# Shifted copies of a depthwise convolution moved from SyncE's queue to ScalarE's, taps one chunk later, zero rows stored from GpSimd's queue

### What does this kernel compute?

```python
def conv_mixer(x, past, w_in, b_in, w_dw, b_dw, g_ln, b_ln, w_out):
    h = x @ w_in + b_in
    u = h[..., :D_CONV] * jax.nn.sigmoid(h[..., D_CONV:])
    if past is None:
        buf = jnp.pad(u, ((0, 0), (CONV_WIDTH - 1, 0), (0, 0)))
    else:
        buf = jnp.concatenate([past.astype(u.dtype), u], axis=1)
    conv = lax.conv_general_dilated(buf, w_dw[:, None, :].astype(u.dtype), window_strides=(1,), padding='VALID',
                                    dimension_numbers=('NWC', 'WIO', 'NWC'), feature_group_count=D_CONV) + b_dw
    y = jax.nn.silu(layer_norm(conv, g_ln, b_ln)) @ w_out
    return y, buf[:, -(CONV_WIDTH - 1):, :]
```

### What was edited?

ScalarE's queue issues shifts 0 and 1 of each chunk (for the last chunk, shifts 1 and 3, SyncE's queue shift 0), behind its sigmoid; SyncE's queue issues weight loads as their places come free. TensorE does the taps of chunk m-2 behind the product of chunk m, and VectorE follows that order. The zero row is a quarter as long, lies elsewhere in SBUF, and is read four times over by each store; all stores but one are issued by GpSimd's queue behind its last copies, with a semaphore of their own that GpSimd and ScalarE wait for at the attention layer.

```diff
-    zrow = place("zrow", A0 + 4 * ACTV + 1024, [P, D])
+    zrow_at = (LIM - KB) // 32 * 32
+    assert zrow_at >= max(cv.at, ff.at)
+    zrow = place("zrow", zrow_at, [P, D // 4])
...
@@ SyncE
-        for u in range(2, RAW):
+        for u in range(2, U_GU):
             load(u)
-        for m in range(DC):
-            shift_rows(sp, m, (0, 1), u4_ready)
-            if RAW + m < U_GU:
-                load(RAW + m)
+        shift_rows(sp, DC - 1, (0,), u4_ready)
...
@@ GpSimd
         for m in range(DC):
             shift_rows(pool, m, (2, 3) if m < DC - 1 else (2,), u4_more)
+        to = [rows_in[SLOTS * b:SLOTS * b + SLOTS] for b in range(MAX_JOBS + 1)]
+        to += [rows_out[SLOTS * b:SLOTS * b + SLOTS] for b in range(NEXP + 1, MAX_JOBS + 1)]
+        to += [rows_out[LEAST_OUT:LEAST_OUT + HALF], rows_out[LEAST_OUT + HALF:NEXP * SLOTS], rows_out[NEXP * SLOTS:(NEXP + 1) * SLOTS]]
+        pool.wait_ge(zrow_made, 1)
+        for o in to:
+            n = o.shape[0]
+            pool.dma_start(o.rearrange("p (a n) -> p a n", a=4), zrow[0:n].unsqueeze(1).broadcast_to([n, 4, D // 4])).then_inc(zeroed, 16)
+        pool.wait_ge(zeroed, ZERO_STORES * 16)
+        pool.wait_ge(y_st, 16)
         pool.wait_ge(unit_used, U_MIN)
...
@@ ScalarE
-        def clear_rows(i):
-
-            if i == 0:
-                act.wait_ge(zrow_made, 1)
-            to = [rows_in[SLOTS * b:SLOTS * b + SLOTS] for b in range(MAX_JOBS + 1)]
-            to += [rows_out[SLOTS * b:SLOTS * b + SLOTS] for b in range(NEXP + 1, MAX_JOBS + 1)]
-            to += [rows_out[0:SLOTS], rows_out[LEAST_OUT:LEAST_OUT + HALF], rows_out[LEAST_OUT + HALF:NEXP * SLOTS], rows_out[NEXP * SLOTS:(NEXP + 1) * SLOTS]]
-            for o in to[i::5]:
-                act.dma_start(o, zrow[0:o.shape[0]]).then_inc(y_st, 16)
...
             nc.scalar.activation(gate[:, m % 2], ps[:, group_bank(G_CIN + m) + 1, 0:T], ACT.Sigmoid,
                                  bias=b_in[:, DC + m:DC + m + 1]).then_inc(gate_ready, 1)
-            if m == DC - 1:
-                shift_rows(act, m, (3,), u4_ready)
-            if m >= 3:
-                clear_rows(m - 3)
+            shift_rows(act, m, (0, 1) if m < DC - 1 else (1, 3), u4_ready)
...
         squares(0, range(DC - 2))
-        act.wait_ge(y_st, ZERO_STORES * 16)
+        act.wait_ge(zrow_made, 1)
+        act.dma_start(rows_out[0:SLOTS].rearrange("p (a n) -> p a n", a=4), zrow[:].unsqueeze(1).broadcast_to([P, 4, D // 4])).then_inc(y_st, 16)
...
         act.wait_ge(unit_used, U_MIN)
+        act.wait_ge(zeroed, ZERO_STORES * 16)
+        act.wait_ge(y_st, 16)
...
@@ VectorE
             if m >= 2:
-                v.wait_ge(tap_w_used, m - 1)
+                add_taps(m - 2)
             every = [P, SHIFTS, TAP_STEPS, GROUP]
             V.tensor_tensor(tap_w[:, m % 2], ident4[:].unsqueeze(1).unsqueeze(1).broadcast_to(every),
                             w4[:, :, m].unsqueeze(3).broadcast_to(every), ALU.mult).then_inc(tap_w_ready, 1)
-            if m >= 1:
-                add_taps(m - 1)
         settle()
         first_mean(0)
+        v.wait_ge(ln_ready, DC - 2)
         distance(0, range(DC - 2))
+        add_taps(6)
         add_taps(7)
...
@@ TensorE
-            if m_ >= 1:
-                taps(m_ - 1)
+            if m_ >= 2:
+                taps(m_ - 2)
             if 3 <= m_ <= 6:
                 pe.wait_ge(ln_ready, m_ - 2)
                 m = sum_up(ln_banks[0][0], work[:, m_ - 3], m_ == 3, m_ == 6)
         m.then_inc(ln_mean, 1)
+        taps(6)
         taps(7)
```

More of the change, by code:

```diff
@@ L538, in build @@
     y_st = sem("y_st")
+    zeroed = sem("zeroed")
     slots_ready = sem("slots_ready")
@@ L975, in _ @@
         pool.wait_ge(rt_act, 6)
-        pool.wait_ge(y_st, ZERO_STORES * 16)
+        pool.wait_ge(y_st, 16)
         pool.wait_ge(slots_ready, 1)
@@ L1279, in y_out @@
             act.wait_ge(unit_used, j * JOB_UNITS + (FIRST_JOBS * JOB_UNITS + U_MOE))
-            act.wait_ge(y_st, j * 16 + ZERO_STORES * 16)
+            act.wait_ge(y_st, j * 16 + 16)
             nc.scalar.activation(y_row[:], ps[:, 4:6, :].rearrange("p b n -> p (b n)"), ACT.Copy).then_inc(m_yc, 1)
@@ L1390, in _ @@
         act.wait_ge(last_pe, 2)
-        act.wait_ge(y_st, n_jobs * 16 + ZERO_STORES * 16)
+        act.wait_ge(y_st, n_jobs * 16 + 16)
         nc.scalar.activation(y_row[:, 0:512], ps[:, 4, :], ACT.Copy).then_inc(last_act, 1)
@@ L2071, in job @@
                 if last and k == 6:
-                    v.wait_ge(y_st, n_jobs * 16 + ZERO_STORES * 16)
+                    v.wait_ge(y_st, n_jobs * 16 + 16)
                     V.tensor_copy(slot_i[:, 1], rows_f).then_inc(last_dve, 1)
@@ L2875 @@
 STORES = 1 + 8 + 4
-ZERO_STORES = MAX_JOBS + 1 + MAX_JOBS - NEXP + 4
+ZERO_STORES = MAX_JOBS + 1 + MAX_JOBS - NEXP + 3
 _INS = ['x_prompt', 'x_sample', 'state_conv', 'cache_ckv', 'cache_krope', 'page_table', 'meta_tokens',
```

### What does the profiler show before the change?

How to read it: one execution, slowest core, us unless ns; L and a number is a source line. 1 busy time by engine, 2 the same in 40 slices (tenths; PEclk the granted TensorE clock), 3 DMA queues, 4 the chain that set the end, 5 groups by cost and what they waited for, 6 DMA issues and landing times.

```text
span 1729.8 us, 27541 instructions
## 1 busy us (share of the span) xinstructions
PE 1607.2 (93%) x10670; PEld 1219.8 (71%) x10670; DVE 998.8 (58%) x1233; ACT 750.9 (43%) x829; POOL 132.7 (8%) x247
## 2 busy tenths in 40 slices
PE   7889999999998999999898989787899999999897
PEld 5667899998975666865355536454688888888685
DVE  5556755446636554573123313231688888888797
ACT  3114543225534222343212312231677777777575
POOL 1320000000020451020000000000000000000300
PEclk9899999999999999989999999898899999999999
DMA  8786455442340441049999999999999999999992
GB/s 233 210 276 171 117 163 152 152 142 83 131 137 6 141 136 56 2 149 386 403 389 403 402 407 400 404 403 382 410 409 366 390 386 365 397 365 377 393 362 109
DMA packets 235132, 465.60 MB, mean 269 GB/s; under 512 B 26613, under 2 KB 124692, under 8 KB 235009
## 3 DMA queue, kind: packets, MB, share of 16 engines
q1 hardware_dynamic: 220318, 429.27, 68.3%
q0 software_dynamic: 8928, 17.55, 3.2%
q10 hardware_dynamic: 5779, 17.31, 2.8%
HBM read 440.86 MB, written 18.76 MB: 266 GB/s over the span
## 4 chain that ended last, share of the span: by engine, by line
PE 75%; DMA 8%; DVE 6%; ACT 4%; SPq 2%; issue 2%; POOL 0%; POOLq 0%; ACTq 0%; DVEq 0%
PE ps L2677 10%; PE ps L2833 8%; PE ps L2834 8%; PE ps L2835 8%; PE ps L2137 7%; PE ps L2139 6%; PE ps L2138 6%; DMA raw<-in_moe_w_gu 4%; PE ps L2670 3%; PE ps L2671 2%; PE ps L2672 2%; DMA raw<-in_moe_w_down 2%; PE ps L2519 2%; PE ps L2482 2%; SPq L774 2%
## 5 line engine op out<-in xcount | busy, mean ns | idle before, releaser
L1988 DVE TENSOR_TENSOR w_lo<-raw,w_hi 128x2048 fp32r<-128x2048 f32 x168 | 383.0, 2291 | 60.0 <-ACT w_hi L1295 59.1
L1295 ACT ACTIVATE w_hi<-raw 128x2048 fp32r<-128x2048 f32 x168 | 322.1, 1919 | 132.8 <-PE ps L2835 117.7
L1994 DVE TENSOR_TENSOR w_lo<-raw,w_hi 128x2048 fp32r<-128x2048 f32 x42 | 96.3, 2292 | 228.5 <-ACT w_hi L1302 228.5
L2137 PE MATMUL ps<-x_hi,w_hi 128*128 128x304 f32 x672 | 208.0, 310 | 2.8 <-DVE x_lo L1540 1.7
L2139 PE MATMUL ps<-x_lo,w_hi 128*128 128x304 f32 x672 | 202.9, 302 | 0.0
L2138 PE MATMUL ps<-x_hi,w_lo 128*128 128x304 f32 x672 | 201.9, 300 | 0.0
L2833 PE MATMUL ps<-w_hi,g_hi 128*128 128x512 f32 x448 | 177.8, 397 | 12.6 <-DVE w_lo L1988 12.5
L2834 PE MATMUL ps<-w_lo,g_hi 128*128 128x512 f32 x448 | 175.8, 393 | 0.0
L2835 PE MATMUL ps<-w_hi,g_lo 128*128 128x512 f32 x448 | 175.8, 392 | 0.0
L1430 DVE TENSOR_TENSOR w_lo<-raw,w_hi 128x2048 fp32r<-128x2048 f32 (+4 forms) x129 | 135.5, 1095 | 66.9 <-ACT w_hi L1030 66.7
L2677 PE MATMUL ps<-raw,g_s 128*32 128x128 f32 (+3 forms) x1920 | 161.9, 379 | 8.5 <-DMA raw<-in_moe_w_gu 8.5
(11 more groups left out here) (462 smaller groups left out, 2494.4 us busy)
## 6 DMA issues: line engine op xcount, KB each, us to landing
raw<-in_moe_w_gu SPq DMA_DIRECT2D x224, 1024.0 KB, 9.5
raw<-in_moe_w_down SPq DMA_DIRECT2D x112, 1024.0 KB, 9.2
raw<-in_ffn_w_gu SPq DMA_DIRECT2D x44, 512.0 KB, 5.0
raw<-in_conv_w_in SPq DMA_DIRECT2D x16, 512.0 KB, 7.7
raw<-in_ffn_w_down SPq DMA_DIRECT2D x16, 512.0 KB, 4.0
kvn<-in_cache_ckv POOLq DMA_DIRECT2D x64, 128.0 KB, 3.4
kvn<-in_cache_ckv SPq DMA_DIRECT2D x64, 128.0 KB, 2.7
rows_in<-zrow ACTq DMA_DIRECT2D x13, 512.0 KB, 4.8
```

What stands on the lines that cost most here:

```text
L1295: nc.scalar.activation(w_hi[:, u % SPLIT], raw[:, u % RAW], ACT.Copy).then_inc(hi_done, 1)
L1988: V.tensor_tensor(w_lo[:, u % SPLIT], raw[:, u % RAW], w_hi[:, u % SPLIT].bitcast(F32), ALU.subtract).then_inc(lo_done, 1)
L1994: V.tensor_tensor(w_lo[:, n % F_SPLIT], first_raw(k), w_hi[:, n % F_SPLIT].bitcast(F32), ALU.subtract).then_inc(lo_done, 1)
L2137: nc.tensor.matmul(out, hi, xh, start=start, stop=False, skip_group_check=True)
```

### How long did it take before?

| | |
|---|---|
| time before, median of 3 | 1729.48 us (1728.28 to 1729.7) |
| profiled execution's own time | 1731.44 us |
| its span | 1729.8 us |
| PE (TensorE) busy | 1607.2 us, 93% |
| DVE (VectorE) busy | 998.8 us, 58% |
| ACT (ScalarE) busy | 750.9 us, 43% |
| POOL (GpSimd) busy | 132.7 us, 8% |
| mean granted TensorE clock | 0.962 of full |

### What was predicted before the run?

The prediction took TensorE waiting for shifted copies as the bound: 37.5 plus products 41.4, taps 20.6, waiting 2.6 and sums about 2 gave 104, last taps at 115 instead of 131; gain about 17, predicted 1713 us, range 1707 to 1720.

### Faster or slower?

Run time stayed within half a per cent, down by 0.35%.

With the change the kernel takes 1723.83 us (median of 13 runs, 1721.65 to 1726.63), beside 1729.18 us for the kernel before on the same chips: a ratio of 0.9965, 95% interval 0.9955 to 0.9975, about 6 us less. Forecast were 1713 us and at best 1707.

A forecast was written before the change was run, and what follows sets the result against it.

The forecast's parts named there:

- all three as savings: Convolution mixer: copies no longer behind weight loads, stores no longer stretching issues, copies given about 17 us to land.
- TensorE was held by the copies, not by its own work: Convolution mixer up to about 137 us: work needs some 75 us after 37.5, yet last taps block starts at 131.2.
- The stretched issues of SyncE's queue were on the path: SyncE's queue, 8 copies a chunk: 5.8 us at first, 10 beside ScalarE's zero-row stores; the change removes this stretch.
- a third saving: Each chunk's copies get two products and a taps block, about 17 us, to land.
- Copies that no longer stand behind weight loads are a saving: SyncE's queue: copies issued between weight loads cost time on TensorE's path, which the change removes; no separate size given.
- 2.6 us of waiting: TensorE's wait for the first copies, a term in the sum putting the last input product's end at 104 us.
- ScalarE's loop keeps up, so TensorE sets the pace: Convolution mixer chunks: ScalarE's issues, split, VectorE's remainder and products loop in 10.4 us, just under TensorE's step of 10.7.
- The last copies leave about 1 us behind the last product: Last chunk: copies go out about 1 us after the last input product, forecast to end at 104 us.
- They then take 9.7 us to their taps, as before: Last chunk: 9.7 us from copies to taps, so the last taps block starts at 115 us instead of 131.
- charged them 0.5 us: Zero stores beside the dense layers' weights, with DMA busy 47%: a cost of about 0.5 us.
- The last taps block falls to 4 to 5 us: End of convolution mixer: last taps block takes 4 to 5 us instead of 5.9.
- The way feared for the other side: Dense layers: GpSimd's 1 KB stores delay weight loads by over 20 us, giving about 1735 us; slower had chance 0.03.

### Why the forecast missed: one of the three parts made the gain, and the other two gave half of it back

The kernel became about 6 us faster (1723.8 beside 1729.2 us, ratio 0.9965, 0.9955 to 0.9975) where 17 us were forecast. The main cause of the gain is the new order on TensorE, the taps of a chunk two input products behind instead of one. Made alone, with the copies still in SyncE's queue and the zero stores still in ScalarE's, it takes the kernel to 1714.8 us (ratio 0.9932, 0.9911 to 0.9953), and the dense layers start at 185.1 us instead of 200.4. With the whole change they start at 193.0. So the order brought 15.3 us, and the two moves of transfers to other queues together took back 7.9. The forecast had counted all three as savings. Moving the stores alone left the time where it was (ratio 1.0006, 0.9991 to 1.0021).

Where the 7.9 us lie, between the kernel with the order alone and the changed one:

| | order alone | the change |
|---|---|---|
| first taps block starts | 47.1 | 49.5 |
| it takes | 3.9 | 5.6 |
| last input product over | 102.6 | 106.7 |
| from there to the last taps block | 13.7 | 17.1 |
| last taps block takes | 5.6 | 5.9 |

Step by step:

- **TensorE was held by the copies, not by its own work.** Right. With the change it works without a gap from 49.5 to 114.1 us.
- **The stretched issues of SyncE's queue were on the path.** Only half right. They were, in the old order: moving the stores alone closed the middle gaps of 2.0, 1.8 and 1.6 us (and lost this again at the last copies). But in the new order they cost nothing there: with the order alone SyncE's eight issues of one chunk still take up to 11.7 us, and TensorE reaches the end of the last product 4.1 us sooner than with the change. The slack of two products and a taps block, counted in the forecast as a third saving, made the other two superfluous.
- **Copies that no longer stand behind weight loads are a saving.** Wrong in sign for the first chunk. That order in one queue also kept the loads out of the copies' way. With the loads let go, the first taps block started at 49.5; with the loads held until the first copies had landed, and ScalarE still issuing, at 47.1, and the copies' median landing fell from 6.3 to 4.1 us. The forecast had 2.6 us of waiting here, the trace 5.0, and the block behind the longer wait ran 5.6 us instead of 3.9, its first 3 us at a granted clock of about 0.5. The Trainium skill, page "DMA: Bandwidth & Descriptors", section "Issuing engines are not separate DMA queues", says that transfers started by different engines end up on the same 16 DMA engines and interleave; these 2.4 us agree.
- **ScalarE's loop keeps up, so TensorE sets the pace.** Right: ScalarE's turns take 10 to 12 us beside a step of about 11 on TensorE, and TensorE never waited for a split unit.
- **The last copies leave about 1 us behind the last product.** Wrong: 4.4 us (106.7 to 111.0), for two reasons that lie over each other. Two buffers hold the copies, and the last chunk's must wait for the taps of the chunk two before, which the new order puts behind the last product; the order alone pays for this too (3.9 us, 102.6 to 106.5). And ScalarE splits a weight unit behind the copies of the chunk before, which held VectorE's last gated product back to 111.0. Putting the split ahead of the copies left 3.9 us; that and a third buffer for the last chunk left 1.3.
- **They then take 9.7 us to their taps, as before.** Wrong: 12.8 us. With the zero stores held back until the taps were over it was 10.0. The forecast placed the stores beside the dense layers' work, with DMA busy 47%, and charged them 0.5 us there. They had landed by about 157 us at the latest, while the first unit of those layers starts at 193.0. Their place is right behind the copies that everything waits for, with DMA busy 89%, and for this the forecast had no term.
- **The last taps block falls to 4 to 5 us.** Wrong: 5.9, as before. Ahead of it TensorE was busy 3.1 of 12.8 us, and from 118 to 128 us, so also for the first 4 us of the block, the granted clock was 0.50, the lower of its two levels (1.2 GHz).

By size: 2.6 us up to the end of the last product (2.4 of them at the first copies), some 3.4 at the departure of the last ones, 3.1 at their landing and 1.4 or so in the last block make up the 10 us between the forecast end of the taps (115 and 4.5) and the measured one (129.7). Behind that point everything moved up as forecast: 7.4 us at the end of the taps and 7.4 at the start of the dense layers.

The way feared for the other side, the stores holding up the dense layers' weights, did not come: those layers start 7.4 us sooner. A near relative did when the stores were held back until the last taps: then they met eight small output stores of ScalarE, whose issues grew from 3.5 to 11.5 us, TensorE waited 6.3 us for the sums of a norm, and the kernel was back at 1729.5 us.

Three things stay open. Moving the copies without the stores was not run, so that the 7.9 us are split by waits and not by parts of the change. No run tells whether the stores cost the last copies 3 us by their amount, by their 1 KB pieces or by GpSimd's queue. And with the split ahead and the third buffer 1.2 of the 2.7 us gained at departure were lost again in issue and landing; which transfers took them was not separated.

### What carries over to other kernels?

Give a wait slack by reordering work before moving its transfers to other queues: with one more product between copies and taps, a queue that took 11.7 us for eight issues instead of some 6 held TensorE up nowhere before the last two chunks, while moving the stores alone gained nothing. When a queue carries both urgent copies and bulk loads, its order also serves as a brake on the bulk; whoever splits them up should ask what then runs beside the urgent ones, above all at the first and the last turn, where no slack helps. And a deeper pipeline over the same two buffers pushes the release of a buffer back by one turn: check the last turn's release.

### What did the runs show of the hardware beyond what was expected?

A ScalarE instruction stream can be held by the issue of small stores: eight that take 3.5 us took 11.5 us while bulk stores from GpSimd's queue were under way. And the landing of copies depended on what else was in flight, though another engine's queue had sent it: 12.8 us from first copy to taps with 20 bulk stores of GpSimd's queue beside them, 10.0 us without.
